# The down-projection weight chunks of a mixture of experts move from SyncE's DMA queue to ScalarE's

### Which function is being tuned?

```python
# E = 32 experts, top 4 of each token; rows are grouped by expert into blocks
def expert_block(args):
    xb, e = args
    hu = xb @ w_up[e] + b_up[e]            # w_up[e]:   1024 x 2048
    gate = jnp.minimum(hu[..., ::2], SWIGLU_LIMIT)
    up = jnp.clip(hu[..., 1::2], -SWIGLU_LIMIT, SWIGLU_LIMIT)
    act = (up + 1.0) * gate * jax.nn.sigmoid(SWIGLU_ALPHA * gate)
    return act @ w_down[e] + b_down[e]     # w_down[e]: 1024 x 1024
```

### Which lines change?

SyncE no longer issues the down chunks of experts 1 to n-1. ScalarE does, four in a row, right after it has copied the output rows of the step before (`copy_y`) out of PSUM; the one wait of `copy_y` on `down_used` stands for all four slots. The down chunks of expert 0 stay where they were. The gate weights of the tail, on SyncE, now follow directly on the last up chunks.

```diff
@@ SyncE
-            def load_down_of(i):
-                e = expert_at(i)
-                for c in range(DOWN_CHUNKS):
-                    sp.wait_ge(down_used, (i - 1) * DOWN_CHUNKS + c + 1)
-                    load_down(e, c)
             sp.wait_ge(experts_ready, 1)
             load_up_of(1)
             with sp.Fori(2, 2 * PEELED) as i:
                 load_up_of(i)
-                load_down_of(i - 1)
...
             with sp.Fori(2 * PEELED, n) as i:
                 load_up_of(i)
-                load_down_of(i - 1)
-            load_down_of(n - 1)
@@ ScalarE
+            def load_down_of(i):
+                expert = act.value_load(block_expert[...], min_val=0, max_val=E - 1)
+                for c in range(DOWN_CHUNKS):
+                    rows = slice(c * 2 * P, (c + 1) * 2 * P)
+                    src = w_down[0, bass.ds(expert, 1), rows, :].rearrange("a q n -> (a q) n")
+                    act.dma_start(ring[:, DOWN_SLOT + c, :].rearrange("p (f n) -> p f n", f=2),
+                                  src.rearrange("(f p) n -> p f n", p=P)).then_inc(down_loaded[c], 16)
+
             def expert_step(i, groups, before, after):
                 if before is not None:
                     copy_a(i - 1, before)
@@
                 if before is not None:
                     copy_y(i - 1, before)
+                    load_down_of(i)
```

More of the change, by code:

```diff
@@ L904, in copy_y @@
                 nc.scalar.activation(yg[:, 0:w], ps[:, 4:6, :].rearrange("p a n -> p (a n)")[:, 0:w], ACT.Copy).then_inc(y_ready, 1)
+            def load_down_of(i):
+                expert = act.value_load(block_expert[0:1, i:i + 1] if isinstance(i, int) else block_expert[0:1, bass.ds(i, 1)],
+                                        min_val=0, max_val=E - 1)
+                for c in range(DOWN_CHUNKS):
[3 more added lines that the diff above has]
+                                  src.rearrange("(f p) n -> p f n", p=P)).then_inc(down_loaded[c], 16)
             def expert_step(i, groups, before, after):
```

### What does the profiler show before the change?

The page is one execution under the profiler, slowest core; times in us unless marked ns, Lnnn a source line. Parts: engine busy times, 40 slices in busy tenths (PEclk is TensorE's granted clock), DMA queues, the critical chain, the costliest instruction groups (busy, mean ns, idle before and its releaser), DMA issues.

```text
span 1447.9 us, 19607 instructions
## 1 busy us (share of the span) xinstructions
PE 1322.8 (91%) x7316; PEld 591.7 (41%) x7316; DVE 475.2 (33%) x1167; ACT 262.2 (18%) x423; POOL 101.7 (7%) x122
## 2 busy tenths in 40 slices
PE   4999986996999999989999999999999999999785
PEld 3877864883333333222222322322332232233364
DVE  6736668356732112111111211111121111112463
ACT  4242445230101101000000100000010000001334
POOL 1000000000000100110000001100000110000000
PEclk8999987997999999999999999999999999999988
DMA  7412341215999999999999999999999999998931
GB/s 208 143 57 87 117 162 31 62 60 207 383 366 403 416 415 418 418 404 417 418 415 417 417 418 417 418 417 415 417 417 418 416 417 414 415 417 346 350 130 44
DMA packets 107707, 460.72 MB, mean 318 GB/s; under 512 B 18976, under 2 KB 31928, under 8 KB 74288
## 3 DMA queue, kind: packets, MB, share of 16 engines
q1 hardware_dynamic: 100800, 442.81, 76.7%
q0 software_dynamic: 6720, 16.80, 3.0%
q10 hardware_dynamic: 144, 0.52, 0.1%
HBM read 449.99 MB, written 14.68 MB: 321 GB/s over the span
## 4 chain that ended last, share of the span: by engine, by line
PE 61%; DMA 22%; DVE 8%; SPq 4%; ACT 3%; issue 1%; POOL 0%; ACTq 0%; POOLq 0%; DVEq 0%
PE ps L1279 42%; DMA ring<-in_w_up_dram 19%; PE ps L1040 7%; PE ps L1187 4%; SPq L503 2%; PE ps L1257 2%; DMA ring<-in_w_down_dram 2%; SPq L495 2%; PE ps L1392 1%; DVE xres L1951 1%; DMA y_rows<-zs,scatter_idx 1%; DVE att_s L1635 1%; DVE in_lo L1453 1%; PE ps L1007 1%; DMA ring<-y_rows 1%
## 5 line engine op out<-in xcount | busy, mean ns | idle before, releaser
L1279 PE MATMUL ps<-ring,qkT 128*64 128x512 f32 (+1 forms) x2944 | 587.1, 599 | 36.2 <-DMA ring<-in_w_up_dram 35.7
L1279 PEld LDWEIGHTS ps<-ring,qkT 128*64 128x64 f32 (+1 forms) x2944 | 163.6, 129 | 419.3 <-issue 332.9
L1279 PE MATMUL ps<-ring,xbcT 128*64 128x512 f32 (+1 forms) x1856 | 296.1, 510 | 3.7 <-DMA ring<-in_w_down_dram 3.7
L1736 DVE TENSOR_SCALAR qkT<-ps 128x512 f32<-128x512 f32 (+2 forms) x32 | 26.4, 825 | 512.5 <-PE ps L1279 512.4
L1279 PEld LDWEIGHTS ps<-ring,xbcT 128*64 128x64 f32 (+1 forms) x1856 | 91.0, 125 | 186.3 <-issue 164.4
L663 POOL DMA_INDIRECT y_rows<-zs,scatter_idx x46 | 46.5, 1012 | 870.9 <-ACT zs L904 449.6
L890 ACT ACTIVATE qkT<-ps 128x512 f32<-128x512 f32 (+2 forms) x33 | 23.3, 707 | 357.3 <-PE ps L1257 357.3
L1691 DVE TENSOR_REDUCE slot_tok<-ps 128x1 f32<-128x2 f32 (+1 forms) x34 | 5.5, 161 | 226.0 <-PE ps L1251 226.0
L895 ACT ACTIVATE xbcT<-ps 128x512 f32<-128x512 f32 (+2 forms) x32 | 22.5, 704 | 304.4 <-PE ps L1257 304.4
L653 POOL DMA_INDIRECT zs<-hn_rows,gather_idx x48 | 49.8, 1037 | 381.3 <-issue 347.1
L904 ACT ACTIVATE zs<-ps 128x512 f32<-128x512 f32 (+2 forms) x32 | 22.5, 704 | 271.8 <-PE ps L1279 263.7
(11 more groups left out here) (330 smaller groups left out, 1171.7 us busy)
## 6 DMA issues: line engine op xcount, KB each, us to landing
ring<-in_w_up_dram SPq DMA_DIRECT2D x256, 1024.0 KB, 20.3
ring<-in_w_down_dram SPq DMA_DIRECT2D x128, 1024.0 KB, 24.6
ring<-in_w_in_dram SPq DMA_DIRECT2D x12, 1024.0 KB, 10.3
ring<-y_rows SPq DMA_DIRECT2D x4, 2048.0 KB, 7.8
ring<-in_w_out_dram SPq DMA_DIRECT2D x4, 1024.0 KB, 12.3
ring<-in_w_ple_gate_dram SPq DMA_DIRECT2D x4, 1024.0 KB, 10.5
xres<-in_x_dram SPq DMA_DIRECT2D x4, 512.0 KB, 6.8
hn_rows<-work SPq DMA_DIRECT2D x4, 512.0 KB, 2.6
```

The lines of the kernel that those rows point to most:

```text
L1279: last = mm(ps[p * g.rows:(p + 1) * g.rows, bank, 0:n], stationary, moving[:, p * n:(p + 1) * n], start=start, stop=stop, skip_group_check ...
L1736: v.tensor_scalar(gate, ps[:, 0:banks, 0:BANK:2], SWIGLU_LIMIT, None, ALU.min).then_inc(gate_clamped, 1)
```

### How fast was the old version?

| | before |
|---|---|
| time, median of 3 runs | 1450.54 us (1449.39 to 1451.69) |
| the profiled execution's own time | 1449.77 us |
| its span in the trace | 1447.9 us |
| TensorE matmul busy | 1322.8 us (91%) |
| ScalarE busy | 262.2 us (18%) |
| HBM read | 449.99 MB |
| SyncE's queue (q1) | 442.81 MB, 76.7% of 16 engines' span |
| ScalarE's queue (q10) | 0.52 MB |
| idle of the up and down matmuls (L1279) before them | 36.2 us of it for up chunks, 3.7 us for down chunks |

### What was expected?

The prediction took the expert loop to be bound by DMA transfers, unchanged per step, with a late end moving the last copy from 1353.9 to near 1367: 1450.5 + 13 = 1463.5 us, given as 1464 us, range 1452 to 1500.

### What happened to the run time?

The kernel now needs 3.6% more time.

| | before | after |
|---|---|---|
| median of 4 runs each | 1449.97 us | 1501.47 us (1497.05 to 1509.34) |
| ratio, 95% interval | | 1.036 [1.032, 1.041] |
| profiled execution, its span | 1449.77, 1447.9 us | 1509.34, 1507.3 us |

The change made the kernel slower by 51.5 us.

A forecast was written before the change was run, and what follows sets the result against it.

The forecast's parts named there:

- The loop is bound by the transfers: Expert loop: DMA engines full at 412 to 418 GB/s; twelve chunks take 30 us a step, so it can't get shorter.
- If the queues share evenly, the downs are in after about 20 us and the engines stay full: Expert loop: up chunks come every 5 us until the four downs are in, about 20 us; no cost per step.
- TensorE reaches its lead by waiting a few times early, which costs nothing per step: Early in the loop: TensorE waits until about five ups lie ahead; no cost per step, last SMALL step 7 us late.
- The end is late, because the last four down chunks are only issued after the copy: Loop's end: after the copy, 2 us of latency and 10 us of transfer; last copy near 1367 instead of 1353.9.
- ScalarE's issues are short: ScalarE in the loop: issues short if its queue has room, its copies' time small against their waits; no size given.
- If the engines alternate by row: Expert loop: 8 KB up against 4 KB down; downs take 30 us, 3 us a step over 30 steps, 1540 us.

### Why was the prediction wrong?

The kernel took 51.5 us more (1449.97 to 1501.47 us), four times the 13 us forecast, and above the range that ended at 1500.

**The main cause.** The four down chunks of a step are asked for together, and late, on a queue of their own, beside a queue of up chunks whose rows are twice as long. While both queues are full, the DMA engines serve them by about one row each (448 packets of the up queue and 447 of the down queue in 12 us), so the downs, in 4 KB rows, got 35% of the bytes. The last of the four landed about 26 us after its issue, and TensorE waited 2.5 to 4.2 us for it in all but the last SMALL step of the loop (in one step for two chunks). By then all eight up slots were full and nothing more could be asked for, and in nine of the loop's eleven pairs the engines ran dry, in the one looked at most closely to 102 to 234 GB/s for some 4 us, until the next downs came. With only the down rows made 8 KB long the kernel with the change took 1457.46 us: 44 of the 51.5 us were gone. With only the issues made chunk by chunk, on the same ScalarE queue, it took 1455.02 us. The late issue alone, on the old queue, cost 12.5 us, and the second queue alone, issued chunk by chunk, 4 us. With rows of equal length the whole change cost 14 us; rows of unequal length made it 51.5.

**Step by step.**

- *The loop is bound by the transfers.* Right. Before, the engines were full at 417 GB/s; with 8 KB down rows in the kernel before they moved 421 GB/s, and it took 1443.39 us against 1451.88 for the kernel before on the same chip.
- *If the queues share evenly, the downs are in after about 20 us and the engines stay full.* This step failed. It was marked as a condition, and the whole sum stood on it. The down queue got 35% of the bytes while both queues were full, its last chunk landed after 26 us, and the engines ran dry in nine of the loop's eleven pairs. With rows of equal length the two queues moved 2.61 and 2.90 MB in 14 us, and the argument held: against the kernel before with the same 8 KB rows, the stretch from the first to the last but one copy of output rows grew by 10.4 us (the forecast was that the last SMALL step starts 7 us late), and from there to the last copy by 6.3 us (the forecast was 6).
- *TensorE reaches its lead by waiting a few times early, which costs nothing per step.* The place was right for a part, and the size far too small. Of the 59.4 us between the spans of the two profiled executions, 30.2 arose from the first to the eleventh copy of output rows, nearly all in the peeled steps; 21.1 arose in the ten pairs behind them, where the forecast had nothing; 5.5 came after them, and 2.5 ahead of the first copy, where the two kernels do the same.
- *The end is late, because the last four down chunks are only issued after the copy: some 6 us between the last two copies, 13 us with the late start.* Right in its first part: between the last two copies of output rows lay 9.8 us before and 17.1 us after, 7.3 us more. But the last but one copy was already 53.9 us late, where the forecast had 7. With the late issue put into the kernel before, on its one queue, the kernel took 12.5 us more and the last copy came at 1365.72 us against 1353.88 (the forecast was 1367). That this is so near the forecast is partly luck: 4.9 of its 11.8 us arose in the peeled steps, and not from a shared queue.
- *ScalarE's issues are short.* Right: about 0.4 us each, and the same issues chunk by chunk from ScalarE cost 4 us in all.
- *If the engines alternate by row: the downs take 30 us, 3 us are lost in each of 30 steps, 1540 us.* This was what happened, and it had been given as an extreme and not as a case to be weighed. Its size was too high. The downs took 26 us and not 30, as the up queue had almost nothing out in their first microseconds. In the loop TensorE waited only in the SMALL steps, every second one; a MIDDLE step is long enough for its downs (in one pair the last chunk was wanted 23 us after its issue in the SMALL step, and 27 us after in the MIDDLE one). And the idle time ahead of the up matmuls, 36.2 us before, which the forecast didn't take off, went to zero.

**What the clock added.** TensorE's idle time ahead of the up and down matmuls rose by 26.0 us (39.9 to 65.9), but the matmuls themselves also got 27.2 us longer (883.2 to 910.4; the down matmuls 35.1 longer, the up matmuls 7.9 shorter), together 53.2 of the 59.4 us. After a wait of 3.3 us in the loop the granted clock stood at 0.50, the 1.2 GHz level, and 24 matmuls took 4.70 us instead of 2.92. The Trainium skill ("TensorE: Matmul & The Clock Gate", "Part 1: The HAM clock gate") says that an engine that has idled runs at half rate until it has been busy again; this trace agrees. In the kernels where the waits for downs were short the down matmuls took 299.1 us (late issue on the old queue) and 300.1 us (8 KB down rows), near the 296.1 of before, so the slow matmuls go with the long waits and are no separate cause. No run here held the clock up with the waits left in, so how much of the time would come back is open.

### What carries over to other kernels?

Moving a transfer to another queue is not only a change of who issues it: two full queues split the engines here by the number of rows, so the queue with the shorter rows gets fewer bytes; compare the contiguous lengths before putting an urgent stream beside a bulk one. In a loop that is bound by its transfers, ask at each release whether anything is still in flight: one queue in the order of use with a full backlog forgave a late issue in the steady loop (12.5 us were lost, all at the two ends), and one issue per freed slot forgave the second queue (4 us). The Trainium skill ("DMA: Bandwidth & Descriptors", "Rules for kernel authors") says that spreading transfers over issuing engines brings no bandwidth, as they end on the same 16 engines; the runs here agree: without dry stretches two queues moved 415 GB/s where one moved 417, and with 8 KB down rows 418 where one moved 421.

### What did the runs show of the hardware that had not been expected?

- The split between two full queues followed the rows: 448 packets against 447 in 12 us with rows of 8 KB and 4 KB, 319 rows against 354 in 14 us when both had 8 KB, and 334 packets against 331 in 6 us when both had 4 KB.
- A wait of 2.5 us in the loop of the kernel with the change was followed, about 1.5 us after the matmuls had resumed, by a granted clock of 0.50, and one of 2.9 us by none below 1.00.
- The length of the rows moved a loop that keeps the engines full: 421 GB/s with 8 KB rows throughout, 417 with up rows of 8 KB and down rows of 4 KB, 408 with 4 KB throughout and two issues for each up chunk. The 8 KB down rows (417 to 421 GB/s) were worth 8.5 us of 1452 in the kernel before.
